# Attention's value product: from four-pass fp32 for each query tile to two-part arithmetic for pairs of query tiles

## Chip, cores and metric

The kernel runs on one core of a Trainium2 chip. The metric is the device time of one execution in microseconds (us). A core has TensorE (PE, with its weight loads shown as PEld), VectorE (DVE), ScalarE (ACT), GpSimd (POOL) and SyncE (SP), which here only issues DMAs. Each engine executes its own instructions in the order in which they are written; engines wait for one another through semaphores.

## What is computed

One encoder block on 1024 prompt tokens and 256 sample tokens. Its attention, cut to what matters:

```python
def block_attention(q, k, v):            # 8 query heads, 2 key/value heads, head size 128
    def one_block(qblk):                 # 128 queries
        s = jnp.einsum("bqhgd,bkhd->bhgqk", qblk, k).astype(jnp.float32) * scale
        p = jax.nn.softmax(s, axis=-1)
        return jnp.einsum("bhgqk,bkhd->bqhgd", p.astype(v.dtype), v)
```

The prompt's queries see 1024 keys, the sample's 256. Around it stand the input projections, a gated delta rule branch, the two branch projections, the MLP and a gated per-layer embedding. All data is float32.

## The kernel before

The kernel is written engine by engine, with no scheduler: phases follow one another, and in each phase every engine has its list of instructions with explicit waits. `phase_attention` is one such phase, between the delta rule and `phase_tail` (projections, MLP, output). Its result, the attention's output, is left in SBUF as two parts: `x_hi`, the value rounded to the narrower format fp32r, and `x_lo`, the rest. Most matrix products of the kernel are made of such parts: high x high + high x low + low x high, each of them a one-pass fp32r product. The scores are made in this way too, but the value product is not: `v` and `pT` are plain float32, which PE works off in several passes (two records in the trace for each instruction).

The stage goes through 80 query tiles of 128 queries: head by head, ten tiles in a head, of which eight are full (1024 keys) and two short (256 keys). For tile n:

- PE, `score(n)`: the scores into one of two PSUM slots, 6 products of 512 columns (short: 3 of 256). It runs two tiles ahead.
- DVE, `tile_max(n)`: maximum of the rows, and the bias of the exponential from it.
- ACT, `exps(n)`: exponential of the scores into `pr`, with the sums of the rows.
- DVE, `scale(n)`: reciprocal of the sums, and the probabilities times it.
- PE, `turn_probs(n)`: 8 (short: 2) transposes of 128x128 into `turn`, two PSUM banks that every tile uses.
- DVE, `take_first(n)`, and ACT, `take_second(n)`: the first and the second 512 columns of the turned probabilities out of PSUM into `pT`, both waiting for the same transposes.
- PE, `values(n)`: 8 (short: 2) products of 128 columns, one for each tile of keys, into the output bank.
- ACT, `take_out(n)`, and DVE, `take_low(n)`: the output's high part, and the output less it.

The order of the loops is what matters: DVE's round is the maximum of n+1, scale of n, the low part of an earlier output, first half of n; ACT's is exponential of n+1, second half of n, high part of an earlier output; PE's is scores of n+2, transposes of n, values of n-1. SP loads queries, keys and values at the start and queries of later heads, and two weight tiles for `phase_tail`. In the middle of the stage, ACT and DVE split these two weight tiles (`ring.high`, `ring.low`).

Of the kernel before, what the change touches and what calls it, by code (L numbers as in the profile page):

```python
# [18 lines left out]
F32 = mybir.dt.float32  # L19
F32R = mybir.dt.float32r  # L20
# [1267 lines left out]
def phase_attention(core, ct, d_q, d_k, d_v, x_hi, x_lo, ring, w):  # L1288
# [1 line left out]


    nc = core.nc
    names = ("scores_full", "max_done", "bias_done", "probs_ready", "inv_done", "scaled", "turned", "first_out", "second_out",
             "o_full", "o_high", "o_out")
    S = type("Sems", (), {n: core.sem(n) for n in names})
    q_landed, k_landed, v_landed = core.sems("q_landed"), core.sems("k_landed", AKV), core.sems("v_landed", AKV)
# [1 line left out]
    with ExitStack() as c2:  # L1298
        q = sb(nc, c2, "at_q_in", [P, 2, 2, TOK], F32R)
        kT = sb(nc, c2, "at_kT_in", [P, AKV, 2, TOK], F32R)  # L1300
        v = sb(nc, c2, "at_v_in", [P, AKV, NT, P])
        pr = sb(nc, c2, "at_probs", [P, 2, SEQ])
        pT = sb(nc, c2, "at_probsT", [P, 2, SEQ])
        st = sb(nc, c2, "at_stats", [P, 2, 3])
        score_at = lambda n: core.psum[:, 1024 * (n % 2):1024 * (n % 2) + 1024]
        turn = core.psum[:, 2048:3072]
        out_at = lambda n: core.ps[6 + n % 2][:, 0:P]

        def keys(n):

            return (0, NT_P) if n % NT < NT_P else (NT_P, NT - NT_P)

        def seconds(n):

            return n // NT * NT_P + min(n % NT, NT_P)

        with nc.Block() as block:
            @block.sync
            def _(e):
                def load_keys(kv):  # L1320
                    for part in range(2):
                        e.dma_start(kT[:, kv, part, :].bitcast(F32), d_k[kv, part]).then_inc(k_landed[kv], 16)

                def load_queries(h):
                    e.dma_start(q[:, h % 2, :, :].bitcast(F32), d_q[h].rearrange("n p t -> p n t")).then_inc(q_landed[h % 2], 16)

                def load_values(kv):
                    e.dma_start(v[:, kv], d_v[:, :, kv * P:(kv + 1) * P]).then_inc(v_landed[kv], 16)

                load_queries(0)  # L1330
                load_keys(0)
                load_values(0)
                load_queries(1)
                for kv in range(1, AKV):
                    load_keys(kv)
                    load_values(kv)
                for J in range(2):
                    ring.load(e, J, w(J))
                for h in range(AH):
                    if h + 2 < AH:  # L1340
                        e.wait_ge(S.scores_full, NT * h + NT)
                        load_queries(h + 2)

            @block.tensor
            def _(e):
# [25 lines left out]
                def values(n):  # L1371
                    h = n // NT
                    first, count = keys(n)
                    if n % (GROUP * NT) == 0:
                        e.wait_ge(v_landed[h // GROUP], 16)
                    if n >= 2:
                        e.wait_ge(S.o_out, n - 1)
                    e.wait_ge(S.first_out, n + 1)
                    for j in range(count):
                        if j == 4:  # L1380
                            e.wait_ge(S.second_out, seconds(n) + 1)
                        ins = e.matmul(out_at(n), v[:, h // GROUP, first + j, :], pT[:, n % 2, j * P:(j + 1) * P], start=(j == 0), stop=(j == count - 1))
                    ins.then_inc(S.o_full, 1)
# [12 lines left out]
            def _(e):  # L1396
# [19 lines left out]
                def take_low(n):  # L1416
                    h, i = divmod(n, NT)
                    own = slice(i * P, i * P + P)
                    e.wait_ge(S.o_high, n + 1)
                    e.tensor_tensor(x_lo[:, h, own], out_at(n), x_hi[:, h, own].bitcast(F32), ALU.subtract).then_inc(S.o_out, 1)  # L1420
# [11 lines left out]
                for n in range(TILES - 3, TILES):  # L1432
                    take_low(n)

            @block.scalar
            def _(e):
                def exps(n):
                    sl, cols = n % 2, keys(n)[1] * P
                    e.wait_ge(S.bias_done, n + 1)
                    if n >= 2:  # L1440
                        e.wait_ge(S.turned, n - 1)
                    e.activation(pr[:, sl, 0:cols], score_at(n)[:, 0:cols], ACT.Exp, bias=st[:, sl, 1:2], scale=ATT_SCALE,
                                 accum_out=st[:, sl, 2:3]).then_inc(S.probs_ready, 1)

                def take_second(n):
# [5 lines left out]
                def take_out(n):  # L1451
                    h, i = divmod(n, NT)
                    e.wait_ge(S.o_full, n + 1)
                    e.activation(x_hi[:, h, i * P:(i + 1) * P], out_at(n), ACT.Copy).then_inc(S.o_high, 1)

                exps(0)
                for n in range(TILES):
                    if n + 1 < TILES:
                        exps(n + 1)
                    take_second(n)  # L1460
                    if n >= 2:
                        take_out(n - 2)
                    if n in (2 * NT, 2 * NT + 1):
                        ring.high(e, n - 2 * NT)
                take_out(TILES - 2)
                take_out(TILES - 1)

class Ring:  # L1470
# [748 lines left out]
```

## Time and profile before

| what | us |
|---|---|
| median of 3 runs (3501.0 to 3505.09) | 3501.05 |
| the profiled execution | 3500.08 |
| its span, first to last instruction | 3498.3 |
| PE busy in the span | 2953.3 |
| DVE busy | 1623.2 |
| ACT busy | 899.2 |
| attention: first score product to the tail's first product (1727.18 to 2038.91) | 311.7 |
| in it, one full tile | 4.05 |

The profile is of one execution. Its timeline lists instructions by their start in us after the span's first instruction, with their duration; runs of equal instructions are merged, so the second number of a merged line is from the first one's start to the last one's end. In square brackets stands how long the engine had been idle before, and what released it. Starts matter more than ends: an instruction may start some hundredths before the one ahead of it on its engine has ended, and ends of PE products are modelled. The granted clock of PE has two levels, 2.4 GHz (shown as 1.00) and 1.2 GHz (0.50); the number for a stretch is the mean over it.

### The profile page before, as it was taken

What the parts mean: (1) busy time and instruction counts of PE and PEld (TensorE: products, weight loads), DVE (VectorE), ACT (ScalarE), POOL (GpSimd) and SP (SyncE); (2) the same over time, 40 slices, a digit from 0 to 9 for tenths busy, and PEclk for the clock granted to TensorE, in tenths of its full rate; (3) what the DMA queues carried; (4) which work ended last, traced back from release to release, by engine and by line L of the source; (5) the groups of instructions that cost most, each with busy time, mean ns of one, the idle gap of its engine ahead of it and who ended that gap; (6) DMA issues with size and microseconds to landing.
All of it is one profiled execution on the core that took longest, in us unless ns stands there. A gap on an engine that the chain in (4) does not pass through costs nothing. (4 is left out here: it accounts for less than half of the span.)

```text
span 3498.3 us, 41643 instructions
## 1 busy us (share of the span) xinstructions
PE 2953.3 (84%) x17373; PEld 2476.4 (71%) x17373; DVE 1623.2 (46%) x2172; ACT 899.2 (26%) x1233; POOL 313.1 (9%) x409
## 2 busy tenths in 40 slices
PE   5884216989476994899799989999999999999999
PEld 3663105878365773799788877888888888888877
DVE  5431322895934583243476733433333343434542
ACT  2553001111022451122244445123111111111331
POOL 0000110000000000666200022011000000000110
PEclk7887557999788996899999999999999999999999
DMA  2211455236132222766301046321111111111112
GB/s 89 69 45 43 114 140 163 82 126 180 43 80 68 75 93 79 195 181 183 113 31 46 16 158 235 126 80 36 37 37 37 37 37 42 38 37 37 46 52 58
DMA packets 298337, 295.58 MB, mean 84 GB/s; under 512 B 52635, under 2 KB 254006, under 8 KB 297270
## 3 DMA queue, kind: packets, MB, share of 16 engines
q1 hardware_dynamic: 291104, 257.66, 24.7%
q0 software_dynamic: 6096, 35.00, 2.9%
q8 instruction: 129, 2.11, 0.3%
q10 hardware_dynamic: 966, 0.46, 0.1%
q14 instruction: 42, 0.34, 0.0%
HBM read 205.67 MB, written 87.41 MB: 84 GB/s over the span
## 5 line engine op out<-in xcount | busy, mean ns | idle before, releaser
L366 PE MATMUL psum<-u_hi,w_hi 128*128 128x512 f32 x1296 | 337.6, 370 | 174.2 <-DVE w_lo L355 155.5
L1715 PE MATMUL psum<-x_hi,w_hi 128*128 128x512 f32 (+1 forms) x1536 | 385.8, 359 | 6.2 <-issue 4.7
L1715 PE MATMUL psum<-x_lo,w_hi 128*128 128x512 f32 (+1 forms) x1536 | 383.3, 358 | 0.0
L1715 PE MATMUL psum<-x_hi,w_lo 128*128 128x512 f32 (+1 forms) x1536 | 382.9, 357 | 0.0
L366 PEld LDWEIGHTS psum<-u_hi,w_hi 128*128 128x128 f32 x1296 | 221.8, 194 | 222.6 <-DVE w_lo L355 158.1
L1488 ACT ACTIVATE w_hi<-w_stage 128x1024 fp32r<-128x1024 f32 x96 | 101.6, 1058 | 926.3 <-PE psum L1715 913.4
L366 PE MATMUL psum<-u_lo,w_hi 128*128 128x512 f32 x1296 | 330.1, 364 | 0.0
L366 PE MATMUL psum<-u_hi,w_lo 128*128 128x512 f32 x1296 | 328.1, 362 | 0.0
L1998 DVE TENSOR_TENSOR tail_h<-tail_h,psum 128x1280 f32<-128x1280 f32 x136 | 202.0, 1485 | 248.8 <-PE psum L1715 248.6
L1715 PEld LDWEIGHTS psum<-x_hi,w_hi 128*128 128x128 f32 x1536 | 255.9, 188 | 52.1 <-issue 6.2
L1715 PEld LDWEIGHTS psum<-x_lo,w_hi 128*128 128x128 f32 x1536 | 255.3, 188 | 45.5
L1715 PEld LDWEIGHTS psum<-x_hi,w_lo 128*128 128x128 f32 x1536 | 255.3, 188 | 45.4
L366 PEld LDWEIGHTS psum<-u_lo,w_hi 128*128 128x128 f32 x1296 | 220.8, 193 | 40.1
L366 PEld LDWEIGHTS psum<-u_hi,w_lo 128*128 128x128 f32 x1296 | 219.5, 192 | 39.5
L1715 PE MATMUL psum<-tail_mid_hi,w_hi 128*128 128x512 f32 (+1 forms) x768 | 193.2, 360 | 4.0 <-DVE tail_h L1998 4.0
L2039 DVE SCALAR_TENSOR_TENSOR tail_g<-psum,tail_t 128x1280 f32<-128x1280 f32 x32 | 47.8, 1493 | 315.6 <-PE psum L1715 300.7
L1715 PE MATMUL psum<-tail_mid_lo,w_hi 128*128 128x512 f32 (+1 forms) x768 | 191.4, 357 | 0.0
L1715 PE MATMUL psum<-tail_mid_hi,w_lo 128*128 128x512 f32 (+1 forms) x768 | 191.2, 357 | 0.0
L355 DVE TENSOR_TENSOR w_lo<-w_stage,w_hi 128x1024 fp32r<-128x1024 f32 x54 | 66.1, 1225 | 243.8 <-ACT w_hi L351 241.6
L351 ACT ACTIVATE w_hi<-w_stage 128x1024 fp32r<-128x1024 f32 x54 | 56.9, 1056 | 414.6 <-PE psum L366 290.5
L1222 DVE SCALAR_TENSOR_TENSOR st_state<-st_state,st_decay,psum 128x128 f32<-128x128 f32 x304 | 85.1, 341 | 166.2 <-PE psum L1175 166.2
L1715 PEld LDWEIGHTS psum<-tail_mid_hi,w_hi 128*128 128x128 f32 x768 | 127.3, 188 | 30.7 <-issue 8.9
(231 smaller groups left out, 4295.2 us busy)
## 6 DMA issues: line engine op xcount, KB each, us to landing
w_stage<-in_w_in_dram SPq DMA_DIRECT2D x54, 512.0 KB, 4.1
w_stage<-in_w_up_dram SPq DMA_DIRECT2D x32, 512.0 KB, 4.0
w_stage<-in_w_down_dram SPq DMA_DIRECT2D x32, 512.0 KB, 3.8
dc_rows<-rows_gc_beta SPq DMA_DIRECT2D x40, 256.0 KB, 6.7
gates<-gate_buf SPq DMA_DIRECT2D x16, 640.0 KB, 5.5
st_v<-dn_v SPq DMA_DIRECT2D x20, 512.0 KB, 6.3
st_decay<-rows_decay SPq DMA_DIRECT2D x20, 512.0 KB, 7.5
dn_o<-st_ob SPq DMA_DIRECT2D x80, 128.0 KB, 2.0
```

The source lines that it names most:

```text
L351: e.activation(self.hi[:, s, :], self.stage[:, s, :], ACT.Copy).then_inc(self.high, 1)
L355: e.tensor_tensor(self.lo[:, s, :], self.stage[:, s, :], self.hi[:, s, :].bitcast(F32), ALU.subtract).then_inc(self.split, 1)
L366: ins = e.matmul(outs[c], w(k), x(k)[:, n0:n1], start=(k == 0 and n == 0), stop=(k == n_k - 1 and n == 2))
L1222: ins = e.scalar_tensor_tensor(state[:, g, c, :], state[:, g, c, :], decay[:, it % DEPTH, d, 2 * g + hd, last_tok:last_tok + 1], ps_s[step ...
L1488: e.activation(self.hi[:, J % 2, :] if out is None else out, src, ACT.Copy).then_inc(self.high_done, 1)
L1715: ins = e.matmul(acc_chunk(core, t % 2, c), wt[:, k, cols], x(k)[:, n0:n1], start=(k == 0 and n == 0), stop=(k == n_k - 1 and n == 2))
L1998: e.tensor_tensor(hT[:, o, :], hT[:, o, :], acc_all(core, t % 2), ALU.add).then_inc(S.acc_free, 1)
L2039: e.scalar_tensor_tensor(relu, acc_all(core, t % 2), 0.0, tmp[:, :], ALU.max, ALU.mult).then_inc(S.acc_free, 1)
```

## The change

Turned probabilities and values become pairs of parts: `p_hi` and `p_lo`, `v_hi` and `v_lo`, all in fp32r. ACT copies both halves of the turned probabilities out of PSUM as high parts (`take_high_probs`); DVE subtracts each high part from what stands in PSUM, half by half (`take_low_probs`). The parts of two neighbouring query tiles are laid side by side, so that PE multiplies 256 columns at a time: for each tile of keys three products (high x high, high x low, low x high) for a pair of tiles. The products of a pair are issued in two portions, after the transposes of the two tiles that follow it (`values(m, part)`); for a pair of short tiles all in the first portion. The outputs of a pair are taken out at once, 256 columns. The values are loaded into the buffer of `p_hi` and split at the start of the stage: ACT makes the high parts of both value heads ahead of its first exponential, and DVE the low parts ahead of its first maximum.

```diff
-        v = sb(nc, c2, "at_v_in", [P, AKV, NT, P])
+        v_hi, v_lo = (sb(nc, c2, "at_v_" + part, [P, AKV, NT * P], F32R) for part in ("hi", "lo"))
-        pT = sb(nc, c2, "at_probsT", [P, 2, SEQ])
+        p_hi, p_lo = (sb(nc, c2, "at_probsT_" + part, [P, 2, NT_P * 2 * P], F32R) for part in ("hi", "lo"))
-        out_at = lambda n: core.ps[6 + n % 2][:, 0:P]
+        out_at = lambda m: core.ps[6 + m % 2][:, 0:2 * P]
+        v_in = lambda kv: p_hi[:, kv, 0:NT * P]
+        def of_tile(t, n, j0, j1):
+            return t[:, n // 2 % 2, :].rearrange("p (j s q) -> p j s q", s=2, q=P)[:, j0:j1, n % 2, :]
+        def of_pair(t, m, j):
+            return t[:, m % 2, 2 * P * j:2 * P * (j + 1)]
+        def halves(n):
+            count = keys(n)[1]
+            return [(0, 4), (4, 8)] if count == NT_P else [(0, count)]
+        def parts_before(n):
+            return sum(len(halves(i)) for i in range(n))
...
                 def turn_probs(n):
                     e.wait_ge(S.scaled, n + 1)
                     if n >= 1:
-                        e.wait_ge(S.first_out, n)
-                        e.wait_ge(S.second_out, seconds(n))
+                        e.wait_ge(S.p_done, parts_before(n))
...
+                def values(m, part):
+                    first, count = keys(2 * m)
+                    kv = 2 * m // (GROUP * NT)
+                    if part >= len(halves(2 * m)):
+                        return
+                    if part == 0:
+                        if m == 0:
+                            e.wait_ge(S.v_done, AKV)
+                        if m >= 2:
+                            e.wait_ge(S.o_out, m - 1)
+                        e.wait_ge(S.p_done, parts_before(2 * m + 2))
+                    for j in range(*halves(2 * m)[part]):
+                        for i, (vv, pp) in enumerate(((v_hi, p_hi), (v_hi, p_lo), (v_lo, p_hi))):
+                            ins = e.matmul(out_at(m), vv[:, kv, (first + j) * P:(first + j + 1) * P], of_pair(pp, m, j),
+                                           start=(j == 0 and i == 0), stop=(j == count - 1 and i == 2))
...
-                for n in range(TILES):
+                for n in range(TILES + 2):
                     if n + 2 < TILES:
                         score(n + 2)
-                    turn_probs(n)
-                    if n >= 1:
-                        values(n - 1)
-                values(TILES - 1)
+                    if n < TILES:
+                        turn_probs(n)
+                    if n >= 2:
+                        values(n // 2 - 1, n % 2)
...
-                def take_first(n):
-                    cols = min(512, keys(n)[1] * P)
-                    e.wait_ge(S.turned, n + 1)
-                    e.tensor_copy(pT[:, n % 2, 0:cols], turn[:, 0:cols]).then_inc(S.first_out, 1)
+                def take_low_probs(n):
+                    for i, (j0, j1) in enumerate(halves(n)):
+                        e.wait_ge(S.p_high, parts_before(n) + i + 1)
+                        e.tensor_tensor(of_tile(p_lo, n, j0, j1), turn[:, j0 * P:j1 * P].rearrange("p (j q) -> p j q", q=P),
+                                        of_tile(p_hi, n, j0, j1).bitcast(F32), ALU.subtract).then_inc(S.p_done, 1)
...
+                for kv in range(AKV):
+                    e.wait_ge(S.v_high, kv + 1)
+                    e.tensor_tensor(v_lo[:, kv, :], v_in(kv).bitcast(F32), v_hi[:, kv, :].bitcast(F32), ALU.subtract).then_inc(S.v_done, 1)
                 tile_max(0)
                 for n in range(TILES):
                     if n + 1 < TILES:
                         tile_max(n + 1)
                     scale(n)
-                    if n >= 3:
-                        take_low(n - 3)
-                    take_first(n)
+                    if n >= 5 and n % 2 == 1:
+                        take_low((n - 5) // 2)
+                    take_low_probs(n)
...
-                def take_second(n):
-                    cols = keys(n)[1] * P
-                    if cols > 512:
-                        e.wait_ge(S.turned, n + 1)
-                        e.activation(pT[:, n % 2, 512:cols], turn[:, 512:cols], ACT.Copy).then_inc(S.second_out, 1)
+                def take_high_probs(n):
+                    if n == 0:
+                        e.wait_ge(S.v_done, AKV)
+                    e.wait_ge(S.turned, n + 1)
+                    for j0, j1 in halves(n):
+                        e.activation(of_tile(p_hi, n, j0, j1), turn[:, j0 * P:j1 * P].rearrange("p (j q) -> p j q", q=P), ACT.Copy).then_inc(S.p_high, 1)
...
+                for kv in range(AKV):
+                    e.wait_ge(v_landed[kv], 16)
+                    e.activation(v_hi[:, kv, :], v_in(kv).bitcast(F32), ACT.Copy).then_inc(S.v_high, 1)
                 exps(0)
```

How the instructions stand now, at two places. First DVE, one round in the middle of a head, before (L1400 is `tile_max`, L1407 and L1409 are `scale`, L1414 is `take_first`, L1420 is `take_low`):

```order
L1414 COPY at_probsT<-psum 128x512
L1400 TENSOR_REDUCE at_stats<-psum 128x1
L1402 TENSOR_SCALAR at_stats<-at_stats 128x1
L1407 RECIPROCAL at_stats<-at_stats 128x1
L1409 TENSOR_SCALAR at_probs<-at_probs,at_stats 128x1024
L1420 TENSOR_TENSOR x_lo<-psum,x_hi 128x128
L1414 COPY at_probsT<-psum 128x512
```

The same round after the change (L1430 is `take_low_probs`, L1437 is `take_low`):

```order
L1430 TENSOR_TENSOR at_probsT_lo<-psum,at_probsT_hi 128x4x128 x2
L1416 TENSOR_REDUCE at_stats<-psum 128x1
L1418 TENSOR_SCALAR at_stats<-at_stats 128x1
L1423 RECIPROCAL at_stats<-at_stats 128x1
L1425 TENSOR_SCALAR at_probs<-at_probs,at_stats 128x1024
L1437 TENSOR_TENSOR x_lo<-psum,x_hi 128x256
L1430 TENSOR_TENSOR at_probsT_lo<-psum,at_probsT_hi 128x4x128 x2
```

One copy became two subtractions at the same place in the round, each reading what ACT has written; the output's subtraction is twice as wide and stands in every second round.

Second ACT, the start of the stage, before (L1435 is the branch into the phase, L1442 is `exps`, L1449 is `take_second`):

```order
L1435 UNCONDITIONAL_BRANCH
L1442 ACTIVATE at_probs,at_stats<-psum,at_stats 128x1024 x2
L1449 ACTIVATE at_probsT<-psum 128x512
L1442 ACTIVATE at_probs,at_stats<-psum,at_stats 128x1024
L1449 ACTIVATE at_probsT<-psum 128x512
```

And after it (L1479 splits the values, L1462 is `exps`, L1470 is `take_high_probs`):

```order
L1479 ACTIVATE at_v_hi<-at_probsT_hi 128x1280 x2
L1462 ACTIVATE at_probs,at_stats<-psum,at_stats 128x1024 x2
L1470 ACTIVATE at_probsT_hi<-psum 128x4x128 x2
L1462 ACTIVATE at_probs,at_stats<-psum,at_stats 128x1024
L1470 ACTIVATE at_probsT_hi<-psum 128x4x128 x2
```

Two value copies, which wait for both value loads, moved ahead of the first exponential, and each tile has two copies out of PSUM on ACT where it had one.

## Rows read from the trace of the kernel before

**Rows 1.** Timeline, a full tile: start, duration, engine, line, operation; idle before.
```profile
1860.04 1.95 PE L1382 MATMUL psum<-at_probsT,at_v_in 128*128 128x128 f32 x16
1860.24 0.60 ACT L1449 ACTIVATE at_probsT<-psum 128x512 f32<-128x512 f32 x1 [0.81 <-PE psum L1368]
1860.24 0.69 DVE L1414 COPY at_probsT<-psum 128x512 f32<-128x512 f32 x1 [0.99 <-PE psum L1368]
...
1860.85 1.21 DVE L1400 TENSOR_REDUCE at_stats<-psum 128x1 f32<-128x1024 f32 x1
...
1861.74 1.64 PE L1358 MATMUL psum<-at_kT_in,at_q_in 128*128 128x512 f32 x6
...
1862.36 0.75 DVE L1409 TENSOR_SCALAR at_probs<-at_probs,at_stats 128x1024 f32<-128x1024 f32 x1
1863.02 0.28 DVE L1420 TENSOR_TENSOR x_lo<-psum,x_hi 128x128 fp32r<-128x128 f32 x1
1863.16 0.86 PEld L1368 LDWEIGHTS psum<-tri,at_probs 128*128 128x128 f32 x8 [0.21 <-DVE at_probs L1409]
...
1864.29 0.69 DVE L1414 COPY at_probsT<-psum 128x512 f32<-128x512 f32 x1 [0.98 <-PE psum L1368]
```

**Rows 2.** Waits in 1715 to 2045: total us, times, longest.
```profile
DVE at_probsT L1414 <- PE psum L1368: 83.0, 80, 1.6
```

**Rows 3.** Timeline, the end of the stage.
```profile
2037.98 0.28 ACT L1454 ACTIVATE x_hi<-psum 128x128 fp32r<-128x128 f32 x1 [0.70 <-PE psum L1382]
2038.30 0.29 DVE L1420 TENSOR_TENSOR x_lo<-psum,x_hi 128x128 fp32r<-128x128 f32 x1 [0.69 <-ACT x_hi L1454]
```

**Rows 4.** Groups of DVE by line: count, busy us, mean ns, idle before.
```profile
L879 DVE TENSOR_TENSOR dc_at<-psum,dc_exb 128x512 f32<-128x512 f32 x20 | 13.6, 681 | 1.2 <-POOL dc_exb L905 1.2
...
L285 DVE TENSOR_TENSOR u_lo<-n_tmp,u_hi 128x1280 fp32r<-128x1280 f32 x8 | 11.8, 1486 | 0.0
```

**Rows 5.** Timeline, weight loads of a short tile's score products.
```profile
2026.50 0.42 PEld L1358 LDWEIGHTS psum<-at_kT_in,at_q_in 128*128 128x128 f32 x3
```

**Rows 6.** Groups of ACT by line.
```profile
L281 ACT ACTIVATE u_hi<-n_tmp 128x1280 fp32r<-128x1280 f32 x8 | 10.2, 1271 | 20.3 <-DVE n_tmp L294 20.3
...
L554 ACT ACTIVATE tk<-psum 128x256 f32<-128x256 f32 x8 | 3.1, 386 | 0.0
```

**Rows 7.** Timeline, DVE at the first short tile of a head.
```profile
1766.38 0.42 DVE L1414 COPY at_probsT<-psum 128x256 f32<-128x256 f32 x1 [1.53 <-PE psum L1368]
```

**Rows 8.** Timeline, the start of the stage.
```profile
1724.94 0.99 SPq L1328 DMA_DIRECT2D at_v_in<-at_v  x1
...
1730.11 1.23 DVE L1400 TENSOR_REDUCE at_stats<-psum 128x1 f32<-128x1024 f32 x1 [16.18 <-PE psum L1358]
```

**Rows 9.** The tile at_v_in: its two loads, from issue to landing.
```profile
DMA to landing us min/median/max: 10.2/11.6/13.0
```

**Rows 10.** Timeline of PE, the program's first stage, where PE only transposes.
```profile
14.09 1.97 PE L206 MATMUL psum<-tri,x_in 128*128 128x128 f32 x8 [1.33 <-DMA x_in<-in_x_prompt_dram]
...
25.40 1.09 PE L206 MATMUL psum<-tri,x_in 128*128 128x128 f32 x8 [1.79 <-DMA x_in<-in_x_prompt_dram]
```

**Rows 11.** Stretches there: busy us of five engines, granted clock, DMA share, GB/s.
```profile
14.00:16.00 2.00, 1.91 (x8) 1.57 (x8) 0.65 (x1) 0.00 (x0) 0.00 (x0) 0.50 0.68 244
...
24.00:26.00 2.00, 0.60 (x5) 0.61 (x6) 0.45 (x1) 0.00 (x0) 0.00 (x0) 1.00 0.75 246
26.00:28.00 2.00, 0.69 (x6) 0.45 (x5) 1.29 (x2) 0.00 (x0) 0.00 (x0) 0.70 0.48 154
```

**Rows 12.** Timeline of PE, two pauses elsewhere.
```profile
749.91 0.79 PE L366 MATMUL psum<-u_hi,w_hi 128*128 128x512 f32 x1 [5.28 <-DVE w_lo L355]
...
2059.13 0.70 PE L1732 MATMUL psum<-tail_h,tri 128*128 128x256 f32 x2 [2.86 <-ACT tail_t L1821]
```

**Rows 13.** Stretches around these two pauses, columns as above.
```profile
740.00:760.00 20.00, 14.72 (x67) 12.16 (x66) 19.73 (x19) 2.18 (x2) 0.00 (x0) 0.83 0.20 59
...
2045.00:2065.00 20.00, 16.07 (x77) 12.40 (x76) 5.96 (x4) 9.16 (x10) 5.84 (x2) 1.00 0.71 248
```

**Rows 14.** Groups in 1715 to 2045: weight loads of the score products.
```profile
L1358 PEld LDWEIGHTS psum<-at_kT_in,at_q_in 128*128 128x128 f32 x432 | 75.3, 192 | 27.9 <-issue 14.6 <-ACT at_probs L1442 1.7
```

More of the change, by code:

```diff
@@ L1292, in phase_attention @@
     nc = core.nc
-    names = ("scores_full", "max_done", "bias_done", "probs_ready", "inv_done", "scaled", "turned", "first_out", "second_out",
+    names = ("scores_full", "max_done", "bias_done", "probs_ready", "inv_done", "scaled", "turned", "p_high", "p_done", "v_high", "v_done",
              "o_full", "o_high", "o_out")
@@ L1327, in load_values @@
                 def load_values(kv):
-                    e.dma_start(v[:, kv], d_v[:, :, kv * P:(kv + 1) * P]).then_inc(v_landed[kv], 16)
+                    e.dma_start(v_in(kv).bitcast(F32).rearrange("p (t c) -> p t c", c=P), d_v[:, :, kv * P:(kv + 1) * P]).then_inc(v_landed[kv], 16)
                 load_queries(0)
@@ L1369, in turn_probs @@
                     ins.then_inc(S.turned, 1)
[L1371 to L1383, printed above, removed]
+                def values(m, part):
[13 more added lines that the diff above has]
+                                           start=(j == 0 and i == 0), stop=(j == count - 1 and i == 2))
+                    if part == len(halves(2 * m)) - 1:
+                        ins.then_inc(S.o_full, 1)
                 score(0)
                 score(1)
-                for n in range(TILES):
+                for n in range(TILES + 2):
                     if n + 2 < TILES:
                         score(n + 2)
-                    turn_probs(n)
-                    if n >= 1:
-                        values(n - 1)
-                values(TILES - 1)
+                    if n < TILES:
+                        turn_probs(n)
+                    if n >= 2:
+                        values(n // 2 - 1, n % 2)
             @block.vector
@@ L1409, in scale, with take_low @@
                     e.tensor_scalar(pr[:, sl, 0:cols], pr[:, sl, 0:cols], st[:, sl, 2:3], None, ALU.mult).then_inc(S.scaled, 1)
-                def take_first(n):
-                    cols = min(512, keys(n)[1] * P)
-                    e.wait_ge(S.turned, n + 1)
-                    e.tensor_copy(pT[:, n % 2, 0:cols], turn[:, 0:cols]).then_inc(S.first_out, 1)
[L1416 to L1420, printed above, removed]
+                def take_low_probs(n):
[3 more added lines that the diff above has]
+                                        of_tile(p_hi, n, j0, j1).bitcast(F32), ALU.subtract).then_inc(S.p_done, 1)
+                def take_low(m):
+                    h, i = divmod(2 * m, NT)
+                    own = slice(i * P, i * P + 2 * P)
+                    e.wait_ge(S.o_high, m + 1)
+                    e.tensor_tensor(x_lo[:, h, own], out_at(m), x_hi[:, h, own].bitcast(F32), ALU.subtract).then_inc(S.o_out, 1)
+                for kv in range(AKV):
+                    e.wait_ge(S.v_high, kv + 1)
+                    e.tensor_tensor(v_lo[:, kv, :], v_in(kv).bitcast(F32), v_hi[:, kv, :].bitcast(F32), ALU.subtract).then_inc(S.v_done, 1)
                 tile_max(0)
@@ L1426, in _ @@
                     scale(n)
-                    if n >= 3:
-                        take_low(n - 3)
-                    take_first(n)
+                    if n >= 5 and n % 2 == 1:
+                        take_low((n - 5) // 2)
+                    take_low_probs(n)
                     if n in (2 * NT + 1, 2 * NT + 2):
                         ring.low(e, n - 2 * NT - 1)
-                for n in range(TILES - 3, TILES):
-                    take_low(n)
+                for m in range((TILES - 1 - 5) // 2 + 1, TILES // 2):
+                    take_low(m)
             @block.scalar
@@ L1459, in _ @@
                         exps(n + 1)
-                    take_second(n)
-                    if n >= 2:
-                        take_out(n - 2)
+                    take_high_probs(n)
+                    if n >= 4 and n % 2 == 0:
+                        take_out((n - 4) // 2)
                     if n in (2 * NT, 2 * NT + 1):
                         ring.high(e, n - 2 * NT)
-                take_out(TILES - 2)
-                take_out(TILES - 1)
+                for m in range((TILES - 2 - 4) // 2 + 1, TILES // 2):
+                    take_out(m)
 class Ring:
```

10 lines of the change are left out of this document (4 added, 6 removed).

## Prediction

> **What bounds the kernel now.** The attention stage, the only one that the change touches, is a pipeline over 80 query tiles (8 heads of ten; in each head eight full tiles of 1024 keys and two short ones of 256). I read the timeline of one full tile first, since busy shares do not say which engine sets the pace there: PE and DVE both look loaded. The tile repeats every 4.05 us, from one DVE copy of turned probabilities at 1860.24 to the next at 1864.29 [rows 1]. Between them DVE goes through the copy (0.61 until its next instruction), the maximum and two small steps (1.51) and the scaling (0.80 until the transposes start on PE at 1863.16), and then it waits: the next copy comes 1.13 after the transposes' start. PE sat idle for 0.21 before them, released by DVE's scaling, so PE follows and DVE leads. The loop is scale (DVE), turn (PE), copy (DVE), next maximum (DVE). The list of waits confirms it: DVE's copy waited for PE's transposes at all 80 tiles, 83.0 us in total [rows 2], 1.04 each. Inside that wait DVE fits the 0.28 subtraction for x_lo, free of charge. ACT copies the second half beside DVE's first, and was idle for 0.80 before it, so its exponential of the next tile had been done.
>
> The rest of the program keeps its instructions and their order, so I let it move as a block.
>
> **The change part by part.**
>
> *Full tiles, the main term.* Now ACT takes both halves out of PSUM, as high parts, and DVE subtracts each high part from the same PSUM data. DVE's first subtraction cannot start when the transposes end; it starts when ACT's first copy has ended. The two engines worked side by side behind the same wait; now they stand in line. ACT's copy of 128x512 takes 0.60 [rows 1]; the hand-off from an ACT copy to a DVE subtraction is 0.04 (2037.98 + 0.28 to 2038.30, [rows 3]). That is +0.64 on the loop. The subtraction of 512 columns has an exact relative: 681 ns with one PSUM and one SBUF operand [rows 4], like the 0.69 of the copy that it replaces, so the first is free. The second one is new: 0.61 until the next instruction, as the copy has it. ACT's second half ends near 1.20 + 0.04 after the transposes, and DVE is ready for it at 0.64 + 0.61 = 1.25, so it just hides. Sum 1.25 a tile: 4.05 becomes 5.30, times 64 = **+80.0**. Bounds: ACT 0.55 to 0.65 and its second half late by 0 to 0.08, the subtraction 0.60 to 0.70 (output in four pieces of 128, a form not seen in this trace): 1.18 to 1.43 a tile, 75.5 to 91.5. I take the exact relatives.
>
> What hides behind it: the pair's 128x256 outputs (every second tile) cost DVE and ACT about 0.42 and 0.39 and lie in DVE's wait, now 1.8 long, and in ACT's idle time. Behind DVE's second subtraction stands the next maximum, behind that the scaling for which PE's transposes wait; nobody else waits for either.
>
> *PE.* Eight products of 128 columns (16 records) take from 1860.04 to the scores at 1861.74, 1.70 [rows 1]. They become 12 a tile of 256 columns; the weight loads of three such score products spread over 0.42 [rows 5], so I take 0.12 each and 1.4 a tile. PE saves 0.3, off the path: it runs transposes 0.9, products 1.4 and scores 1.3, or 3.6 of the 5.30. The gain is worth **0**, and PE pauses 1.7 in each tile instead of 0.2.
>
> *Short tiles.* Each gets an ACT copy of 256 columns (386 ns, [rows 6]) plus 0.04 in the loop, while one subtraction replaces one copy: +0.43 x 16 = +6.8 at most. Against it, at the first short tile of a head DVE waits 1.53 now [rows 7] where a full tile waits 0.99, since long products and scores stand ahead of its transposes on PE. Those 0.54 x 8 = 4.3 may go. Bounds -4.3 to +6.8; I take both, **+2.5**.
>
> *The start.* Values must now be split before anything else: ACT's first exponential stands behind the high copies of both value heads, and DVE's first maximum behind both subtractions. The second value load is issued at 1724.94 [rows 8] and lands 13.0 later [rows 9], at 1737.9; before, nothing needed it until tile 40. Then ACT takes 1.27 for 1280 columns [rows 6] and DVE 1.49 [rows 4]: the first maximum starts near 1740.8 instead of 1730.11 [rows 8], **+10.7**. The first value head and the first scores hide behind that landing. Bounds 8 to 14, for the DMA engines are shared with the loads issued just before and after.
>
> *PE's clock.* At the start of the program eight transposes took 1.97 at a granted clock of 0.50 and 1.09 near 1.00 [rows 10, 11], so 0.88 apart. The late start gives PE a pause of ten microseconds, and about two first tiles may run at 1.2 GHz: **+1.8**, 0 to 6. Near the short tiles PE gets pauses over 1.7: 2.6 where the scores ahead are short (run 0.9 + 1.4 + 0.4), and 3.1 after them, where no product is due. A pause of 2.86 in the tail left the clock at 1.00; one of 5.28 near 745 left a stretch of 20 us at a mean of 0.83, which is 6.8 us at 1.2 GHz [rows 12, 13]. The price of such a drop: PE's run of 3.6 doubles to 7.2 and passes 5.30, so 1.9 for each of 1.3 tiles, 2.4. With none to two drops a head: 0 to 38. The pause of 2.86 is the nearest row, so I take one drop in all, rounded up: **+3**.
>
> *Sum.* 80.0 + 0 + 2.5 + 10.7 + 1.8 + 3 = +98.0 on the profiled execution, which took 3500.08 (span 3498.3): 3598.1. The median of the runs shown, 3501.05, is 1.0 above it, so **3599**.
>
> **The rivals.**
>
> *PE sets the pace (faster).* If PE's 3.84 of 4.05 were the real limit, and the added ACT and DVE steps fitted beside it, the products' 0.35 would come off each full tile: 64 x 0.35 = 22, against 12.5 for the start: 3491. It decides once DVE's loop is below PE's 3.6. For it: PE pauses only 0.21 a tile. Against it: that pause ends with DVE's scaling, and DVE's chain grows by an ACT step and a subtraction. 3 in 100.
>
> *The clock falls tile after tile (slower still).* A pause of 1.7 in every tile may let PE drop to 1.2 GHz again and again. If half of the full tiles took 7.2 instead of 5.30: 32 x 1.9 = 61 in place of the 3, so 3657. For it: in the first stage a pause of 1.79, a burst of 1.09 and another pause brought 1.00 down to a mean of 0.70 [rows 10, 11]. Against it: the burst there is 1.1 long, here 3.6, and the tail's pause of 2.86 cost nothing [rows 12, 13]. 10 in 100.
> By the Trainium skill (TensorE: Matmul & The Clock Gate, Part 4: PE-mode transpose) a transpose does not count as PE activity for the clock as a matmul does, so only products and scores would hold the clock up here, and the sum would be this rival's. The trace does not agree: at 24 to 26, when PE had done nothing but transposes since the program began, the granted clock is 1.00 [rows 11], and by the trace the sum stays as above.
>
> *Products bound by weight loads.* Were twelve loads a tile not overlapped, at 0.19 each [rows 14], products would take 2.3 in place of 1.4 and PE's run 4.5, still under 5.30; only tiles beside the short ones would lose, some 1.5 a head: 3611. Inside the range; 5 in 100.
>
> *Only one of the two steps shows.* Were the second subtraction hidden, as the change's split into halves may intend, 64 x 0.64 = 41 and the other 18 would give 3560. But DVE runs in order and the next maximum is written behind it: 2 in 100.
>
> **How the numbers follow.** My forecast has 80 in 100, with a range of its own of 3578 to 3630 from the bounds above (not all at one end). With part of the clock rival the range is **3574 to 3642**. A measurement of this kernel can tell about 0.2%, 7 us, from no change. Slower by more than that: all but the first rival and a remainder, 0.95; same 0.02; faster 0.03.
>
> **What would show it.** In the profile after: a full tile repeats every 5.2 to 5.4; DVE's first subtraction starts when ACT's first copy ends, and its idle time, near 1.7 a tile, is put down to ACT rather than PE; PE's idle time before the transposes grows to about 1.7, released by DVE's scaling; the first maximum is near 1741, the stage some 100 longer, the tail as long as before. I am wrong if the period stays near 4, if PE runs without pause, or if the granted clock in the stage is below 0.9 on average.

## The result and the profile after

The median went from 3502.8 us (four runs, 3501.0 to 3505.09) to **3593.92 us** (four runs, 3593.51 to 3599.0): a ratio of 1.0263, 95% interval 1.0245 to 1.0281. The profiled execution of the changed kernel has a span of 3592.0, that of before 3498.3, so 93.7 are to be found. The forecast was 3599.

First the timeline of one full tile, the place of [rows 1] (start, duration, engine, line, operation; idle before and releaser):

```profile
1870.37 0.86 PEld L1379 LDWEIGHTS psum<-tri,at_probs 128*128 128x128 f32 x8 [1.80 <-DVE at_probs L1425]
1870.37 1.09 PE L1379 MATMUL psum<-tri,at_probs 128*128 128x128 f32 x8 [1.38 <-DVE at_probs L1425]
...
1871.22 0.36 PE L1396 MATMUL psum<-at_probsT_hi,at_v_hi 128*128 128x256 f32 x1
...
1871.50 1.08 ACT L1470 ACTIVATE at_probsT_hi<-psum 128x512 fp32r<-128x512 f32 x2 [0.81 <-PE psum L1379]
...
1872.13 1.29 DVE L1430 TENSOR_TENSOR at_probsT_lo<-psum,at_probsT_hi 128x512 fp32r<-128x512 f32 x2 [1.48 <-ACT at_probsT_hi L1470]
...
1872.74 0.52 PE L1370 MATMUL psum<-at_kT_in,at_q_in 128*128 128x256 f32 x3
1873.33 1.22 DVE L1416 TENSOR_REDUCE at_stats<-psum 128x1 f32<-128x1024 f32 x1
...
1875.65 1.09 PE L1379 MATMUL psum<-tri,at_probs 128*128 128x128 f32 x8 [2.39 <-DVE at_probs L1425]
...
1877.41 1.29 DVE L1430 TENSOR_TENSOR at_probsT_lo<-psum,at_probsT_hi 128x512 fp32r<-128x512 f32 x2 [1.81 <-ACT at_probsT_hi L1470]
```

From one first subtraction (1872.13) to the next (1877.41) the tile takes 5.28. ACT's first copy starts at 1871.50 and DVE 0.63 later, where in [rows 1] both started at 1860.24 together. The two subtractions last 1.20 until the maximum. PE now pauses before 69 of the 80 sets of transposes (third line of the next list), released by DVE's scaling. Its twelve products take 1.52 (1871.22 to 1872.74), against 1.70 for the sixteen records of before.

The list of waits of the stage (total us, times, longest) has a new releaser in DVE's row of [rows 2]:

```profile
PEld psum L1379 <- DVE at_probs L1425: 132.2, 79, 4.4
DVE at_probsT_lo L1430 <- ACT at_probsT_hi L1470: 128.8, 80, 4.0
PE psum L1379 <- DVE at_probs L1425: 103.1, 69, 3.9
```

The 83.0 us that DVE waited for PE are gone; it waits 128.8 for ACT's copies, 1.6 a tile. Two groups by line show that the new form costs what its relatives did (687 ns with output in four pieces, 681 in [rows 4]):

```profile
L1430 DVE TENSOR_TENSOR at_probsT_lo<-psum,at_probsT_hi 128x512 fp32r<-128x512 f32 x128 | 82.5, 687 | 115.3 <-ACT at_probsT_hi L1470 115.3
...
L1470 ACT ACTIVATE at_probsT_hi<-psum 128x512 fp32r<-128x512 f32 x128 | 69.5, 595 | 65.8 <-PE psum L1379 65.8
```

The start of the stage, to be laid beside [rows 8]:

```profile
1723.28 0.97 SPq L1340 DMA_DIRECT2D at_probsT_hi<-at_v  x1
...
1725.59 5.46 PE L1370 MATMUL psum<-at_kT_in,at_q_in 128*128 128x512 f32 x12 [14.53 <-DMA at_kT_in<-at_qk]
...
1736.35 1.27 ACT L1479 ACTIVATE at_v_hi<-at_probsT_hi 128x1280 fp32r<-128x1280 f32 x1 [7.51 <-DMA at_probsT_hi<-at_v]
1737.65 1.49 DVE L1441 TENSOR_TENSOR at_v_lo<-at_probsT_hi,at_v_hi 128x1280 fp32r<-128x1280 f32 x1 [7.28 <-ACT at_v_hi L1479]
1739.06 1.22 DVE L1416 TENSOR_REDUCE at_stats<-psum 128x1 f32<-128x1024 f32 x1
...
1744.48 1.49 PE L1379 MATMUL psum<-tri,at_probs 128*128 128x128 f32 x8
```

ACT waited for the second value load until 1736.35, 13.07 after its issue. The first maximum comes 13.47 after the first scores; before it was 2.93 (1727.18 to 1730.11).

Where the 93.7 lie, between points that both timelines have (last maximum: before 2032.94, after 2122.97; the tail's first product: 2038.91 and 2129.71):

| stretch | difference, us |
|---|---|
| to the first scores (the execution was that much earlier) | -1.59 |
| first scores to first maximum | +10.54 |
| first maximum to last maximum (302.83 to 383.91) | +81.08 |
| last maximum to the tail's first product | +0.77 |
| the tail (1459.39 to 1462.29) | +2.90 |

### The profile page after: what moved, and what is told of

Its sections match the earlier page's. It is cut to its first block and busy times, and to the rows that moved or that the text cites. A ratio compares the mean times of both kernels' runs of the same rounds, so it can differ in the third digit from the quotient of the medians.

```text
span 3592.0 us, 41128 instructions
## 1 busy us (share of the span) xinstructions
PE 2965.1 (83%) x17101; PEld 2476.6 (69%) x17101; DVE 1659.5 (46%) x2198; ACT 934.5 (26%) x1275; POOL 312.7 (9%) x409
## 5 line engine op out<-in xcount | busy, mean ns | idle before, releaser
L1379 PE MATMUL psum<-tri,at_probs 128*128 128x128 f32 x544 | 84.3, 299 | 103.3 <-DVE at_probs L1425 103.1
```

## The experiments

The theory: DVE's loop sets the pace, and the change lengthens it by a copy that DVE must wait for and a subtraction more; the start is the value loads. Rivals: the clock has fallen tile after tile, or one of the two steps is hidden. All numbers are read as in the table; a round is the time from one maximum to the next, "ten tiles" is one head, from the maximum of its first tile to that of the next head's, or the range over the second and the fourth to seventh heads where they differ by more than 0.1. Every ratio is to runs of the kernel before that were taken beside the kernel in question; their medians lie between 3499.3 and 3502.8, so the medians of different rows can be compared to some 3 us only.

| kernel | round of a full tile | ten tiles | first maximum | median | ratio to before (95%) |
|---|---|---|---|---|---|
| before | 4.05 | 38.15 | 1730.11 | 3502.8 | |
| after | 5.28 | 47.6 to 48.3 | 1739.06 | 3593.92 | 1.0263 (1.0245 to 1.0281) |
| e5_no_second | 4.69 | 42.6 to 43.5 | 1747.00 | 3562.92 | 1.0174 (1.0154 to 1.0195) |
| e6_no_handoff | 4.69 | 42.5 to 43.4 | 1739.49 | 3552.08 | 1.0143 (1.0123 to 1.0164) |
| e7_pe_more | 5.28 | 47.10 | 1743.73 | 3591.43 | 1.0257 (1.0239 to 1.0274) |
| e1_start | 5.28 | 48.0 to 48.4 | 1728.63 | 3584.96 | 1.0236 (1.0219 to 1.0253) |
| e2_max | 3.97 | 37.72 | 1737.88 | 3512.45 | 1.0041 (1.0027 to 1.0055) |
| e3_both | 3.96 | 37.73 | 1726.18 | 3499.05 | 0.9997 (0.9988 to 1.0007) |
| e8_scale | 3.71 and 4.16 | 36.26 | 1731.66 | 3489.33 | 0.9972 (0.9962 to 0.9981) |
| e9_before_scale | 6.00 | 53.9 to 54.5 | 1729.91 | 3619.47 | 1.0344 (1.0327 to 1.0361) |
| e10_before_max | 4.04 | 35.70 | 1726.43 | 3476.98 | 0.9938 (0.9921 to 0.9954) |
| e11_before_scale_low | 4.04 | 35.75 | 1729.98 | 3480.20 | 0.9940 (0.9924 to 0.9957) |

**e5_no_second** takes the second subtraction away.

```diff
                 def take_low_probs(n):
                     for i, (j0, j1) in enumerate(halves(n)):
                         e.wait_ge(S.p_high, parts_before(n) + i + 1)
+                        if i == 1:
+                            e.sem_inc(S.p_done, 1)
+                            continue
...
+                e.memset(p_lo[:, :, :].bitcast(F32), 0.0)
                 tile_max(0)
```

> The changed kernel without DVE's second subtraction in full tiles: the low part of the second half is left out of the product (its buffer holds zeros, written once at the start behind the wait for the values). PE and ACT do all that they did. Theory (DVE's loop sets the pace, the second subtraction stands in it): the round of a full tile falls from 5.28 by the 0.61 from one subtraction's start to the next instruction, to 4.67; 64 x 0.61 = 39 less, about 3555. Rival (PE's products or its clock set the pace, or the second half was hidden): the round stays at 5.28 and the time at 3594.

DVE's timeline of one tile, and the zeroing ahead of the first tile:

```profile
1743.61 3.47 DVE L1445 MEMSET at_probsT_lo<- 128x4096 f32 x1 [0.80 <-issue]
1747.00 1.16 DVE L1416 TENSOR_REDUCE at_stats<-psum 128x1 f32<-128x1024 f32 x1
...
1857.46 0.69 DVE L1433 TENSOR_TENSOR at_probsT_lo<-psum,at_probsT_hi 128x512 fp32r<-128x512 f32 x1 [1.48 <-ACT at_probsT_hi L1474]
1858.07 1.22 DVE L1416 TENSOR_REDUCE at_stats<-psum 128x1 f32<-128x1024 f32 x1
```

The round falls by 0.59, to 4.69: the second subtraction was fully exposed. The time came out 8 above the expectation. The zeroing, which the expectation had left out, is 4.3 of it (0.80 of idle time and 3.47). The rest is not due to the edit as far as the trace shows: the first scores start at 1729.19 instead of 1725.59, ahead of everything edited, and the median of the two runs is 2.9 above the profiled one (3560.04).

**e6_no_handoff** lets DVE start on one half when the transposes end, beside ACT's copy of the other half. That half's subtraction takes v_hi in place of a high part, so it needs nothing of ACT; ACT's second copy then waits for DVE's first subtraction, and PE for both engines (those lines are left out).

```diff
+                    for j0, j1 in reversed(parts):
+                        high = of_tile(p_hi, n, j0, j1).bitcast(F32)
+                        if len(parts) == 2 and j0 > 0:
+                            e.wait_ge(S.turned, n + 1)
+                            high = v_hi[:, 0, 0:512].bitcast(F32).rearrange("p (j q) -> p j q", q=P)
```

> The changed kernel with DVE starting on the second half at once when the transposes end, beside ACT's copy of the first half, as both did in the kernel before; then DVE subtracts in the first half, and ACT copies the second. DVE subtracts a constant tile in place of the high part there, so the low parts of the second half are wrong in value, not in amount of work. Theory (the wait of DVE for ACT's copy, 0.60 + 0.04, stands in the loop): the round of a full tile falls from 5.28 to about 4.67, 64 x 0.61 = 39 less, about 3555. Rival (the hand-off is covered by something, the second subtraction alone costs 1.2): 5.28, 3594.

```profile
1854.05 0.69 DVE L1438 TENSOR_TENSOR at_probsT_lo<-psum,at_v_hi 128x512 fp32r<-128x512 f32 x1 [1.19 <-PE psum L1380]
1854.67 0.69 DVE L1438 TENSOR_TENSOR at_probsT_lo<-psum,at_probsT_hi 128x512 fp32r<-128x512 f32 x1
1855.28 1.21 DVE L1418 TENSOR_REDUCE at_stats<-psum 128x1 f32<-128x1024 f32 x1
...
1858.73 0.69 DVE L1438 TENSOR_TENSOR at_probsT_lo<-psum,at_v_hi 128x512 fp32r<-128x512 f32 x1 [0.85 <-PE psum L1380]
```

DVE's first subtraction waits for PE again, as DVE's copy does in [rows 1], and the round is 4.69: the hand-off is worth 0.60. Together 0.59 + 0.60 = 1.19 of the 1.23. The rival by which only one step shows is refuted from both sides. The time, 3552.08, came out 3 below the expectation.

**e7_pe_more** gives PE more to do: some scores are computed again, so that it pauses less.

```diff
+                    again = 2 if 3 <= i <= 7 else 4 if i >= NT_P else 1
+                    for b in [b for _ in range(again) for b in range(0, count * P, 512)]:
```

> The changed kernel with more work on PE in its pauses: the scores of full tiles 3 to 7 of each head are computed twice, those of the two short tiles four times, each time afresh, so that the result is the same. That is 8 x (5 x 1.3 + 2 x 3 x 0.36) = 69 us of additional PE time. Theory (PE is off the path and the only cost of its pauses is the granted clock falling in a few rounds): the rounds of 6.1 to 6.2 in the middle and at the end of each head go back to 5.28, 5 to 8 us less, about 3587. Rival (PE sets the pace): up to 69 more, 3660.

In the changed kernel most heads have one round near 6.1 (or part of it), some two. One such place in PE's timeline (L1379 is transposes, L1370 scores):

```profile
1798.12 1.09 PE L1379 MATMUL psum<-tri,at_probs 128*128 128x128 f32 x8 [2.09 <-DVE at_probs L1425]
...
1798.97 1.64 PE L1370 MATMUL psum<-at_kT_in,at_q_in 128*128 128x512 f32 x6
...
1803.40 1.97 PE L1379 MATMUL psum<-tri,at_probs 128*128 128x128 f32 x8 [2.79 <-DVE at_probs L1425]
```

This is the tile at which no product is due: the run is 2.5 and the pause before the next 2.79, after which the transposes take 1.97, the duration of granted clock 0.50 in [rows 10, 11]. Stretches from first to last maximum (columns as in [rows 11]), of the changed kernel, then of e7:

```profile
1739.06:2122.97 383.91, 279.06 (x1746) 238.80 (x1746) 251.25 (x496) 171.77 (x339) 0.00 (x0) 0.94 0.06 21
```

```profile
1743.73:2121.29 377.56, 336.06 (x2130) 286.47 (x2130) 251.16 (x496) 171.94 (x339) 0.00 (x0) 0.99 0.06 22
```

With 57 us more of PE work the stretch is 6.35 shorter, the clock is 0.99, and every full round is 5.28 but the one after the start and two in the third head, where before had two slow ones too. So PE's work is off the path, and the clock cost is 6.35, not the 61 of the rival. The median moved by only 2.5, which is within the spread of the runs, and the miss against the expectation lies ahead of the stage: in this profile the first scores start at 1730.23 instead of 1725.59. Why, in code that is the same, stays open; over the twelve profiles that start lies between 1723.2 and 1730.2.

**e1_start** lands the values in a free part of x_lo and splits each value head where DVE waits anyway.

```diff
-        v_in = lambda kv: p_hi[:, kv, 0:NT * P]
+        v_in = lambda kv: x_lo[:, AH - AKV + kv, :]
...
+                    if n in (0, 6):
+                        low_values(n // 6)
                     take_low_probs(n)
```

> The changed kernel with the values landing in a part of x_lo that is free until head 6, so that the first value head is split by DVE in the wait after the first scaling, and the second at tiles 5 and 6, long before tile 40 needs it. Theory: the first maximum starts where the scores allow it, about 3 us after PE's first product instead of 13.5, and PE has no long pause before its third scores: 10.5 from the start and about 2 from the clock less, about 3581. Rival (the wait for the second value load was covered by the cold start of PE or by loads that share the DMA engines): under 4 less, 3590 or more.

The first maximum moves from 1739.06 to 1728.63 (10.4), as expected. The gain of 2 from the clock did not come: two early rounds take 6.16 (in one of them a pause of PE of 2.80 stands before the transposes), so the slow rounds of the first head are not only a result of the late start, and the stretch between the maxima is 384.92, 1.0 longer than in the changed kernel.

**e2_max, e3_both and e8_scale** keep the change and reorder DVE. In e2 the maximum of tile n+2 fills the wait for ACT; e3 is e2 with the early start; e8 is e3 with the next scaling in that wait, too.

```diff
                 tile_max(0)
+                tile_max(1)
                 for n in range(TILES):
-                    if n + 1 < TILES:
-                        tile_max(n + 1)
                     scale(n)
+                    if n + 2 < TILES:
+                        tile_max(n + 2)
```

> The changed kernel with one move on DVE: the maximum of tile n+2 stands behind the scaling of tile n, that is in the wait for PE's transposes and ACT's first copy (1.8 long), in place of the maximum of tile n+1 ahead of the scaling. Theory (the round is a chain of waits through DVE, not work of any one engine): the maximum and its small step, 1.3, leave the loop; the round becomes scaling with its reciprocal 0.98, transposes 1.13, ACT 0.64, two subtractions 1.24, about 4.0; 64 x 1.28 = 82 less, about 3512. Rival (DVE's or PE's sheer work sets the pace): nothing to gain by order, 5.28, 3594.

> The same move of the maximum together with the early start (values landing in a free part of x_lo, second head split at tiles 5 and 6). Theory: both gains add, 82 + 12.5 less than the changed kernel, about 3500, the time of the kernel before. Rival: the early start gains nothing once the rounds are short, 3512.

> The changed kernel with the early start and DVE's order moved further: behind the subtractions of tile n-1 come the maximum of n+2 and the scaling of n+1, both in the wait for the transposes and ACT's copy of tile n. Theory: the chain that is left (transposes 1.13, ACT 0.64, subtractions 1.24) is 3.0, shorter than DVE's own work of 1.31 + 0.98 + 1.24 + 0.21 = 3.74, which now sets the round, with PE's 3.6 close behind; 64 x 1.54 = 99 and 12.5 less than the changed kernel, about 3482, 20 under the kernel before. Rival (PE's run of 3.6 with its waits is the bound at about 4.0): 3500.

e2 and e3 came out within 1 us of their expectations (3512.45 and 3499.05): a maximum in the wait takes 1.3 off each round. e8 gained 10 more, 7 less than expected. Its DVE and PE rows of two rounds:

```profile
1859.62 1.22 DVE L1416 TENSOR_REDUCE at_stats<-psum 128x1 f32<-128x1024 f32 x1 [0.70 <-PE psum L1370]
...
1863.33 1.22 DVE L1416 TENSOR_REDUCE at_stats<-psum 128x1 f32<-128x1024 f32 x1
1863.56 1.06 PE L1379 MATMUL psum<-tri,at_probs 128*128 128x128 f32 x8 [0.29 <-DVE at_probsT_lo L1430]
...
1867.49 1.23 DVE L1416 TENSOR_REDUCE at_stats<-psum 128x1 f32<-128x1024 f32 x1 [0.69 <-PE psum L1370]
```

Rounds of 3.71 (no wait, with the output's subtraction in it) and 4.16 (0.69 of wait for scores) alternate, so DVE and PE now hold each other up in turn and the mean is 3.93. The expectation, a loop without waits, had 3.74.

**e9_before_scale, e10_before_max and e11_before_scale_low** put the same order into the kernel before, without the change, to see what the order is worth alone. e9 moves maximum and scaling ahead; e10 moves the maximum and leaves the output's subtraction ahead of it; e11 is e9 with the output's subtraction ahead.

```diff
                 tile_max(0)
+                tile_max(1)
+                scale(0)
                 for n in range(TILES):
+                    if n + 2 < TILES:
+                        tile_max(n + 2)
                     if n + 1 < TILES:
-                        tile_max(n + 1)
-                    scale(n)
+                        scale(n + 1)
                     if n >= 3:
                         take_low(n - 3)
```

```diff
                 tile_max(0)
+                tile_max(1)
                 for n in range(TILES):
-                    if n + 1 < TILES:
-                        tile_max(n + 1)
                     scale(n)
                     if n >= 3:
                         take_low(n - 3)
+                    if n + 2 < TILES:
+                        tile_max(n + 2)
```

> The kernel before (four-pass value product) with the same order on DVE as the last: maximum of n+2 and scaling of n+1 in the wait for the transposes of tile n. Theory: DVE's work of 1.31 + 0.98 + 0.28 + 0.61 = 3.2 is below PE's 3.84, so PE sets the round at 3.84 to 3.9: 64 x 0.18 = 12 less than the kernel before, about 3490; against the same order with the change it shows what the change's cheaper products are worth where PE binds, about 8. Rival (PE can't run without pause here for another reason): 3501.

> The kernel before (four-pass value product) with the maximum of tile n+2 moved into DVE's wait behind the scaling of tile n, and the subtraction for an earlier output ahead of it, since PE's value product waits for that. Theory: DVE's chain falls to 0.98 + 0.28 + 1.31 + 0.61 = 3.2, so PE's 3.84 sets the round: 64 x 0.18 = 12 less than the kernel before, about 3488, and 11 under the changed kernel with the same move and an early start (3499). Rival (PE's pause of 0.21 is not DVE's doing): 3500.

> The kernel before with maximum of n+2 and scaling of n+1 in DVE's wait, as in the run that came out at 3619, but with the subtraction for an earlier output ahead of both. Theory (the 3619 came from a chain through the output bank: scores, maximum, scaling, subtraction, value product, next scores, 6.0 a round): without it PE sets the round at 3.84, about 3488. Rival (scaling ahead is bad in itself for this kernel): above 3550.

e9 missed by 129 us. Its timeline shows a chain that the expectation had not seen:

```profile
1858.38 2.05 PE L1382 MATMUL psum<-at_probsT,at_v_in 128*128 128x128 f32 x16 [1.69 <-DVE x_lo L1420]
1860.19 1.63 PE L1358 MATMUL psum<-at_kT_in,at_q_in 128*128 128x512 f32 x6
...
1861.85 1.23 DVE L1400 TENSOR_REDUCE at_stats<-psum 128x1 f32<-128x1024 f32 x1 [2.93 <-PE psum L1358]
...
1864.04 0.28 DVE L1420 TENSOR_TENSOR x_lo<-psum,x_hi 128x128 fp32r<-128x128 f32 x1
...
1864.38 2.05 PE L1382 MATMUL psum<-at_probsT,at_v_in 128*128 128x128 f32 x16 [1.69 <-DVE x_lo L1420]
```

PE's products wait for the output's subtraction, which frees their bank; that stands behind the maximum, which waits for scores, which stand behind those products. The loop takes 6.00. e11, which only puts the output's subtraction first, is 139 us faster, as this chain says.

e10 gained more than expected (3476.98, not 3488), yet its full round is still 4.04, where 3.84 was expected. PE's rows say why:

```profile
1853.37 1.03 PE L1368 MATMUL psum<-tri,at_probs 128*128 128x128 f32 x8
...
1854.24 1.95 PE L1382 MATMUL psum<-at_probsT,at_v_in 128*128 128x128 f32 x16
...
1855.95 1.62 PE L1358 MATMUL psum<-at_kT_in,at_q_in 128*128 128x512 f32 x6
...
1857.41 1.03 PE L1368 MATMUL psum<-tri,at_probs 128*128 128x128 f32 x8
```

Transposes 0.87, products 1.71, scores 1.46: PE never pauses and needs 4.04 by itself. The gain, 2.45 a head, is all in the rounds at and beside the short tiles. e10 is the fastest kernel of this study, 0.62% below before (ratio 0.9938); with the best order tried, the changed kernel (e8) is 0.28% below (0.9972). The two intervals do not meet: with the better order on both sides, the change still loses about 0.34%, some 12 us. The runs do not say where those 12 us lie, and the changed kernel was tried in the orders of e2, e3 and e8 only.

## Why the prediction was right

- **Full tiles (+80.0).** Right in mechanism and size: 1.23 a tile in place of 1.25, 64 x 1.23 = 78.7. The full tile's step shows in eight rounds of each head: the last of them holds a short maximum and goes from 3.25 to 4.48, also 1.23. Hand-off and second subtraction measured 0.60 and 0.59 when taken away singly; ACT's second copy hides, as predicted (1.20 from the first subtraction to the maximum).
- **PE (0).** Right: products are cheaper (1.52, predicted 1.4) and e7 shows that PE has room. Weight loads do not bound them: that rival had 2.3.
- **The start (+10.7).** 10.54, and e1 gets 10.4 of it back.
- **Short tiles (+2.5).** Wrong, and outside its bounds of -4.3 to +6.8. What is left of the 81.08 after full tiles (78.7), clock (6.35 and 1.85, below) and 0.5 at two tiles of the third head is -6.3. In rounds: the two that hold the steps of short tiles went from 3.13 to 2.35 and from 3.39 to 3.29, 0.88 less a head. The first is the round of [rows 7]. Before, then after:

```profile
1764.48 1.64 PE L1358 MATMUL psum<-at_kT_in,at_q_in 128*128 128x512 f32 x6
1765.96 0.38 PE L1368 MATMUL psum<-tri,at_probs 128*128 128x128 f32 x2
```

```profile
1786.00 0.44 PE L1379 MATMUL psum<-tri,at_probs 128*128 128x128 f32 x2 [0.17 <-DVE at_probs L1425]
1786.47 0.38 ACT L1470 ACTIVATE at_probsT_hi<-psum 128x256 fp32r<-128x256 f32 x1 [0.39 <-PE psum L1379]
1786.89 0.43 DVE L1430 TENSOR_TENSOR at_probsT_lo<-psum,at_probsT_hi 128x256 fp32r<-128x256 f32 x1 [0.95 <-ACT at_probsT_hi L1470]
```

  Before, the two transposes stood behind the scores on PE, and DVE waited 1.53. After, PE is idle when DVE's scaling ends, and DVE waits 0.95 with ACT's copy in it. The step that failed is the yardstick: the prediction let the wait fall to 0.99, as in a full tile, but that wait is for eight transposes (1.13 from their start to the copy), and two need 0.47. That pays for ACT's 0.42 and more, so both bounds were too high.
- **PE's clock (+1.8 and +3).** The cold start was right: the second round is 7.53 and not 5.28, before 4.45 and not 4.05, 1.85 in difference. The drops in the stage were mis-sized twice. Where one drop was taken, the granted clock falls to 0.50 ten times between the two maxima after the start, and e7 keeps one of them. And where 2.4 was taken for a drop, PE's whole run doubled, a round outside the third head grows by at most 0.88 (6.16 for 5.28): eight transposes take 1.97 instead of 1.09, and the rest of PE's run is off the path at either clock. Together 6.35 (e7) instead of 3; the two errors have opposite signs, so that the term is off by no more than 3.35 is luck. The step that failed first was the choice of the tail's pause of 2.86 [rows 12] as the row that decides. In the changed kernel a pause of 2.87 left the clock up, too, one of 2.79 directly after it did not, and neither did one of 2.40:

```profile
1750.23 1.09 PE L1379 MATMUL psum<-tri,at_probs 128*128 128x128 f32 x8 [2.87 <-DVE at_probs L1425]
...
1755.51 1.88 PE L1379 MATMUL psum<-tri,at_probs 128*128 128x128 f32 x8 [2.79 <-DVE at_probs L1425]
...
1922.90 1.97 PE L1379 MATMUL psum<-tri,at_probs 128*128 128x128 f32 x8 [2.40 <-DVE at_probs L1425]
```

  So the length of a pause does not decide by itself; what else does was not tested. In the tail itself the same pause has grown to 2.99 and now costs the clock as well:

```profile
2150.73 0.70 PE L1755 MATMUL psum<-tail_h,tri 128*128 128x256 f32 x2 [2.99 <-ACT tail_t L1844]
2151.08 1.17 PE L1738 MATMUL psum<-x_hi,w_hi 128*128 128x512 f32 x3
2152.04 1.27 PE L1738 MATMUL psum<-x_lo,w_hi 128*128 128x512 f32 x3
...
2155.15 0.74 PE L1738 MATMUL psum<-x_lo,w_hi 128*128 128x512 f32 x3
```

  The twelve products from 2151.08 to 2155.15 take 4.07, at a granted clock of 0.59 (2151.00 to 2155.20); in the kernel before, the same twelve take 2.52 (2059.48 to 2062.00), at 1.00. So this is 1.55 of the tail's 2.90. "The tail as long as before" was wrong by that. Of the rest, 0.66 is a longer pause of PE ahead of its first transposes in the tail (1.74 for 1.08, released by ACT in both); the other 0.7 were not traced.
- **The rival by which the clock falls in half of the tiles** did not happen: the granted clock between the maxima is 0.94. By the Trainium skill (TensorE: Matmul & The Clock Gate, Part 4: PE-mode transpose) transposes would not hold the clock up. The prediction's row against it, 1.00 after nothing but transposes [rows 11], stands; no run here took transposes away, so nothing more is shown.
- **What bounds the kernel before** was read half right. The 0.21 before the transposes in [rows 1] stands in the row of weight loads; the row of the transposes themselves has none:

```profile
1863.22 1.04 PE L1368 MATMUL psum<-tri,at_probs 128*128 128x128 f32 x8
```

  The scores start at 1861.74 and take 1.64, so they end at 1863.38, behind that load. The transposes start 1.48 after the scores, and in the rows of e10 above, where PE does not pause, 1.46. e10 and e11 show PE's own round, 4.04. So before, DVE's loop (4.05) and PE's were equal to 0.01. For this change it made no difference, since DVE's loop grew. It did mislead the expectations of e9 to e11.

The sum hid two errors of opposite sign: short tiles 8.8 too high, clock in stage and tail some 5 too low (3.35 and 1.55). That the total came out some 5 us from the forecast is therefore in part luck; the main term, 78.7 of the 93.7, is not.

## What to carry to other kernels

Two engines that empty a PSUM bank side by side lose that overlap when one needs the other's output: the first engine's whole copy goes into the loop, plus what is added behind it. Before a change is costed at an engine, ask what the engine in order could do in the new wait; here a maximum moved into it (e2) brought the ratio from 1.0263 to 1.0041, which is about 78 of the 92 us. When a loop looks bound by one engine, read the pause on the row of products, not of weight loads, and price the other engine's own round before expecting anything from a better order.

## What the runs showed of the hardware

- The length of one pause of PE does not tell whether the clock falls. Pauses of 2.79 and 2.99 were followed by half clock; one of 2.86 in the kernel before [rows 12] and one of 2.87 in the changed kernel (1750.23) were not. Of the eight pauses of 2.4 in the changed kernel, each after a run of 2.9, two were (before 1922.90 and 2018.78). Pauses of 1.4 to 2.1 were not in the changed kernel, but in e1 the clock fell within 1.5 of the end of two pauses of 2.09 (before 2030.24 and 2078.39). Adding 57 us of PE work took out nine of ten drops and made the stage 6.35 shorter.
- A drop of the clock cost a round of the stage at most 0.88 outside the third head, what its eight transposes lose (1.97 for 1.09), because PE's other work was off the path.
- A subtraction of 512 columns from PSUM whose output goes out in four pieces of 128 takes 687 ns, as with plain output (681 ns).
- One product of 128 columns in plain f32 shows as two records and takes 0.21 in a row of eight (1.70); one of 256 columns in fp32r takes 0.13 in a row of twelve (1.52). Two-part arithmetic for pairs of tiles is thus cheaper on PE, 1.52 against 1.70 a tile, even with three products for one.
